# Six quads with seven block products in a joint pair, low halves in place, and the first block sum made by an adding transfer

## The chip, the cores and the metric

The kernel runs on one core of one Trainium2 chip. The metric is the time of one execution in microseconds (us); lower is better. Engines are named as in the profile: PE (TensorE, matmuls), PEld (its weight loads), DVE (VectorE), ACT (ScalarE), POOL (GpSimd) and SP (SyncE, which here only issues transfers).

## What is computed

One layer of an encoder over 256 tokens of width 4096, in float32 with tight accuracy:

```python
h = rms_norm(x, norm_g[i])
x = x + windowed_gqa(h, attn_w_in[j], q_g, k_g, sink, w_out)       # 8 key/value heads, 4 queries each
x = per_layer_embed(x, p[i], ple_norm_g[i], ple_w_gate[i], ple_w_proj[i])
...
def windowed_gqa(h, w_in, q_g, k_g, sink, w_out):
    u = h @ w_in                                                   # 4096 x 10240
    q, k, v, z = jnp.split(u, [Q_W, Q_W + KV_W, Q_W + 2 * KV_W], axis=-1)
    ...
    return (o * jax.nn.silu(z)) @ w_out
```

The change touches the part of `h @ w_in` that makes the queries of head group c+1 and the gate z of group c, which the kernel computes together, while the attention of group c runs between the products.

## The kernel before

**Products in two halves.** A float32 matmul is made of three matmuls in a reduced format: with every operand split as top half plus low half, low weights x top activations, top x top, and top weights x low activations are added in PSUM. So a weight block that lands in SBUF is first rounded by ACT into its top half (a `hi`), then DVE subtracts the top half from the block and writes the low half (a `lo`), and then PE runs three matmuls of 512 columns for each block product.

**Stages.** Keys, values and the first queries (to 225 us in the trace); then seven *joint pairs* c = 0..6; then the last gate columns; then the output projection and the per-layer gate, in four pairs each (from 939 us). The change is in the joint pairs and in what hands over to and from them; the later stages only get new names for their buffers.

**A joint pair** multiplies all 4096 rows of two 512-column blocks of `w_in` (queries of group c+1, gate of group c). The rows are taken as 16 *quads* of 256, in the order of the table `JOINT`. A dense quad is two *units* h = 0, 1 with four block products each (2 token blocks x 2 column blocks), so 12 matmuls a unit and 24 a quad. Four quads (`JOINT_SEVEN`) are multiplied with seven block products in place of eight (a Strassen/Winograd scheme): four units, 21 matmuls. For those DVE first makes sums of the weight blocks (`joint_sums_1`, `joint_sums_2`: one instruction of 1024 elements a partition and two of 512) and ACT and DVE split the sums like blocks. The combinations of the activations (`ext_at`) are made once before. Four banks (`JP1, JP5, JP6, JP7`) hold the products that are shared; `joint_p1` (ACT) and `joint_products_added` (four DVE instructions) combine them at the end of the pair.

**What sets the order.** Each engine runs its own list in order; semaphores join the lists. `joint_pair` of each engine walks the units of a pair; in ACT's list a unit is its `hi`, in DVE's its `lo`, in PE's its matmuls. The steps of the attention are put between units by `attention(c, unit)`. PE waits for `lo_done` of a unit and counts `pe_half` up behind its last matmul; `pe_half` is what frees buffers.

**Buffers.** A block lands in one of three *sets* of two slots (`raw` 0-1, `raw` 2-3 and a place in `stage`); SP issues the load of a quad into its set as soon as DVE has written the low halves of the set's last quad (`raw_free`, waiting on `lo_done`). The low halves of before lie in other slots (`slots`), and so do the top halves.

Of the kernel before, what the change touches and what calls it, by code (L numbers as in the profile page):

```python
# [40 lines left out]
P = 128  # L41
# [4 lines left out]
N = 512  # L46
# [51 lines left out]
JOINT = (0, 1, 2, 3, 4, 5, 7, 6, 9, 8, 11, 10, 13, 12, 14, 15)  # L98
JOINT_SEVEN = (6, 8, 10, 12)
JOINT_SETS = (4, 0, 2, 4, 0, 2, 0, 4, 0, 2, 0, 4, 0, 2, 0, 2)  # L100
JOINT_LOADS = (0, 1, 2, 3, 4, 5, 7, 6, 9, 8, 11, 10, 13, 12, 14, 15)
BLOCK_STEP = 11
JP1, JP6, JP5, JP7 = 6, 4, 5, 7
J_FIRST_SUMS = 17
# [3 lines left out]
class Joint:  # L108
# [32 lines left out]
def joint_plan(first):  # L141

    slot_free = [-RING + k + 1 for k in range(RING)] + [-5, -3]
    raw_free = [-RING + k + 1 for k in range(RING)] + [None, None]
    for turn in range(1 if first else 2):
        quads, unit, nth = [], 0, 0
        for pos, i in enumerate(JOINT):
            seven = i in JOINT_SEVEN
            if seven:
                slots = (4, 2, 3, 0)  # L150
            elif pos < 7:
                slots = (2, 3) if pos % 2 else (0, 1)
            else:
                slots = {QUADS - 1: (4, 5), QUADS - 2: (1, 2)}.get(pos, (1, 5))
            q = Joint(pos, i, seven, unit, JOINT_SETS[pos], slots, first, nth)
            nth += seven
            q.slot_free = tuple(slot_free[k] for k in slots)
            for h, k in enumerate(slots):
                slot_free[k] = unit + (q.units if q.by_tile else h + 1)
# [12 lines left out]
    return quads, slot_free


J_FIRST, J_NEXT = joint_plan(True)[0], joint_plan(False)[0]
J_UNITS = sum(q.units for q in J_NEXT)
J_SLOT_FREE = joint_plan(False)[1]
J_LOADS = {k: sum(q.raw == k for q in J_NEXT) for k in (0, 2, RING)}
# [80 lines left out]
def plan():  # L259
# [43 lines left out]
    for _, kind, q in events:  # L303
# [3 lines left out]
        if free[STAGE] is None or q.pair == 0 and (STAGE, q.stage) not in used:  # L307
            free[STAGE] = (stage_from, stage_from)
        if free[SUMS] is None or q.pair == 0 and (SUMS, q.stage) not in used:
            free[SUMS] = (sums_from, sums_from)  # L310
        if kind:
            k = min(range(6), key=lambda k: (free[k][1], k != SUMS))
# [16 lines left out]
def encoder_layer(nc, x, xT, pT, norm_gT, w_in, q_gT, k_gT, sink, w_out, ple_gT, w_gate, w_proj, out):  # L329
# [4 lines left out]
    with ctx:  # L334
# [76 lines left out]
        moved_at = {6: (hi_flat[:, 0:512], hi_flat[:, 512:1024]), 8: (hi_flat[:, 2048:2560], lo_flat[:, 384:896])}  # L411
        ext_first = ext_arena[:, :, :].rearrange("q a n -> q (a n)")[:, 1280:2048]
# [163 lines left out]
        def _(sp):  # L576
# [41 lines left out]
            def load_joint(c, q, moved):  # L618

                for h in range(2):  # L620
# [3 lines left out]
                    dst = joint_raw(q.raw, moved)[:, h, :]  # L624
# [22 lines left out]
            for i in range(HALVES):  # L647
                sp.wait_ge(lo_done, U_LAST + i - (RING - 1))
# [87 lines left out]
        def _(pool):  # L736
# [32 lines left out]
            with pool.Fori(0, N_KV - 1) as c:  # L769
                group(c)  # L770
# [1771 lines left out]
```

## Time and profile before

| what | value |
|---|---|
| median of 3 runs | 1631.75 us (1631.04 to 1632.74) |
| the profiled execution | 1631.17 us, its span 1629.4 us |
| busy in the span | PE 99%, DVE 84%, ACT 60%, POOL 2% |
| one joint pair (six windows from 321.4 us on) | 93.6 or 93.7 us, in which PE is busy throughout, DVE 72.5 to 76.0, ACT 55.9 to 57.0 |
| all seven pairs | about 657 us of the 1629 |

The span reaches from the first to the last instruction; the time of an execution is 1.8 us longer than the span here. PE's matmuls overlap: each is shown for about 0.39 us, but one starts every 0.227 us, so the cost of a matmul is the distance of two starts. DVE's and ACT's instructions overlap their neighbours by some 0.09 us too.

### The profile page before, as it was taken

The page shows a single profiled execution, that of the slowest core. Times are in us where ns is not written, and L with a number is a line of the kernel's source. Part 1 is how long each engine was busy: PE and PEld are TensorE (multiplying, and loading weights), DVE is VectorE, ACT ScalarE, POOL GpSimd, SP SyncE. Part 2 cuts the span into 40 slices and gives each one's busy share as a digit, 9 for nine tenths or more (in the row PEclk, how much of TensorE's full clock was granted, in tenths as well). Part 3 has the DMA queues.
Part 4 walks back from the last instruction along what each step waited for, and adds up shares of the span by engine and source line. Part 5 has one row for each costly group of instructions (what it writes and reads, how often), then busy time and mean ns, then how long its engine had stood idle before and what let it go on. Part 6 is the DMA issues. An engine that isn't in the chain of part 4 may idle for free.

```text
span 1629.4 us, 21698 instructions
## 1 busy us (share of the span) xinstructions
PE 1620.5 (99%) x7494; PEld 1350.4 (83%) x7494; DVE 1363.0 (84%) x1698; ACT 978.4 (60%) x1392; POOL 32.4 (2%) x30
## 2 busy tenths in 40 slices
PE   9999999999999999999999999999999999999998
PEld 7888888888888888888888888888888888888887
DVE  6778867778787877868787789999989978999999
ACT  6654555556665665656666655656665756666664
POOL 1010000000000000000000000000000000000000
PEclk9999999999999999999999999999999999999999
DMA  8766665646556564755555576667676666757664
GB/s 310 220 183 187 200 214 161 206 141 219 166 162 191 172 200 145 221 163 183 179 154 181 187 219 218 235 194 258 196 256 206 228 211 184 252 187 238 224 207 130
DMA packets 132751, 325.39 MB, mean 200 GB/s; under 512 B 10560, under 2 KB 15168, under 8 KB 132672
## 3 DMA queue, kind: packets, MB, share of 16 engines
q1 hardware_dynamic: 130720, 320.64, 61.2%
q0 software_dynamic: 816, 3.15, 1.1%
q8 instruction: 46, 0.75, 0.2%
q10 hardware_dynamic: 1136, 0.57, 0.1%
q14 instruction: 33, 0.27, 0.1%
HBM read 315.93 MB, written 8.39 MB: 199 GB/s over the span
## 4 chain that ended last, share of the span: by engine, by line
PE 93%; DVE 5%; issue 1%; ACT 1%; DMA 0%; SPq 0%; DVEq 0%; ACTq 0%
PE bank L2290 12%; PE bank L2293 12%; PE bank L2292 12%; PE bank L2397 12%; PE bank L2399 12%; PE bank L2400 12%; PE bank L2087 3%; PE bank L2088 3%; PE bank L2089 3%; PE bank L2161 2%; PE bank L2162 2%; PE bank L2163 2%; PE bank L2224 1%; PE bank L2142 1%; DVE raw_lo L1764 1%
## 5 line engine op out<-in xcount | busy, mean ns | idle before, releaser
L2290 PE MATMUL bank<-w_lo,aT_hi 128*128 128x512 f32 x588 | 231.0, 393 | 0.0
L2293 PE MATMUL bank<-w_hi,aT_lo 128*128 128x512 f32 x588 | 229.2, 390 | 0.0
L2292 PE MATMUL bank<-w_hi,aT_hi 128*128 128x512 f32 x588 | 229.0, 389 | 0.0
L1455 DVE TENSOR_TENSOR w_lo<-weights,w_hi 128x1024 fp32r<-128x1024 f32 x119 | 145.4, 1222 | 86.8 <-ACT w_hi L862 86.8
L2399 PE MATMUL bank<-w_hi,aT_hi 128*128 128x512 f32 x454 | 176.7, 389 | 0.0
L2400 PE MATMUL bank<-w_hi,aT_lo 128*128 128x512 f32 x454 | 176.7, 389 | 0.0
L862 ACT ACTIVATE w_hi<-weights 128x1024 fp32r<-128x1024 f32 x119 | 125.5, 1055 | 68.1 <-PE bank L2293 65.3
L983 ACT ACTIVATE w_hi<-weights 128x1024 fp32r<-128x1024 f32 (+1 forms) x134 | 126.9, 982 | 55.0 <-PE bank L2400 28.6
L2293 PEld LDWEIGHTS bank<-w_hi,aT_lo 128*128 128x128 f32 x588 | 110.4, 188 | 23.4
L2290 PEld LDWEIGHTS bank<-w_lo,aT_hi 128*128 128x128 f32 x588 | 110.5, 188 | 22.5 <-DVE w_lo L1455 0.2
L2292 PEld LDWEIGHTS bank<-w_hi,aT_hi 128*128 128x128 f32 x588 | 110.5, 188 | 21.6
L2397 PE MATMUL bank<-raw_lo,aT_hi 128*128 128x512 f32 x316 | 123.6, 391 | 0.3 <-DVE raw_lo L1764 0.3
L2397 PE MATMUL bank<-w_lo,aT_hi 128*128 128x512 f32 x294 | 115.1, 391 | 0.8 <-DVE w_lo L1764 0.5
L1315 DVE TENSOR_TENSOR w_lo<-weights,w_hi 128x1024 fp32r<-128x1024 f32 x68 | 82.9, 1222 | 31.4 <-ACT w_hi L789 30.9
L789 ACT ACTIVATE w_hi<-weights 128x1024 fp32r<-128x1024 f32 x68 | 71.8, 1057 | 55.8 <-PE bank L2163 24.5
L2400 PEld LDWEIGHTS bank<-w_hi,aT_lo 128*128 128x128 f32 x454 | 85.2, 188 | 17.7
L2399 PEld LDWEIGHTS bank<-w_hi,aT_hi 128*128 128x128 f32 x454 | 85.3, 188 | 17.4
L1764 DVE TENSOR_TENSOR raw_lo<-weights,w_hi 128x1024 fp32r<-128x1024 f32 (+1 forms) x78 | 85.2, 1104 | 5.8 <-ACT w_hi L983 4.0
L2087 PE MATMUL bank<-w_lo,aT_hi 128*128 128x512 f32 x216 | 84.7, 392 | 0.0
L2088 PE MATMUL bank<-w_hi,aT_hi 128*128 128x512 f32 x216 | 84.2, 390 | 0.0
L2089 PE MATMUL bank<-w_hi,aT_lo 128*128 128x512 f32 x216 | 84.1, 389 | 0.0
L862 ACT ACTIVATE w_hi<-stage 128x1024 fp32r<-128x1024 f32 x42 | 44.4, 1057 | 49.1 <-PE bank L2293 44.6
(503 smaller groups left out, 3974.5 us busy)
## 6 DMA issues: line engine op xcount, KB each, us to landing
weights<-in_w_in_dram SPq DMA_DIRECT2D x262, 512.0 KB, 3.8
weights<-in_w_gate_dram SPq DMA_DIRECT2D x106, 512.0 KB, 4.7
weights<-in_w_out_dram SPq DMA_DIRECT2D x102, 512.0 KB, 4.5
stage<-in_w_in_dram SPq DMA_DIRECT2D x56, 512.0 KB, 3.7
stage<-in_w_out_dram SPq DMA_DIRECT2D x26, 512.0 KB, 4.7
stage<-in_w_gate_dram SPq DMA_DIRECT2D x22, 512.0 KB, 4.8
arena<-in_x_dram SPq DMA_DIRECT2D x4, 1024.0 KB, 6.3
out_dram<-arena SPq DMA_DIRECT2D x4, 1024.0 KB, 5.1
```

The lines of the kernel that those rows point to most:

```text
L862: nc.scalar.activation(dst[:, 0:N] if q.seven and h == 0 else dst, src, ACT.Copy).then_inc(hi_done, 1)
L983: nc.scalar.activation(unit_hi(q, h)[:, cols], unit_src(q, h)[:, cols], ACT.Copy).then_inc(hi_done, 1)
L1455: nc.vector.tensor_tensor(dst, src, top, ALU.subtract).then_inc(lo_done, 1)
L2087: nc.tensor.matmul(outs[t][:, :], ahi, wlo, start=first and jj == 0, stop=False)
L2088: nc.tensor.matmul(outs[t][:, :], ahi, whi, start=False, stop=False)
L2089: last = nc.tensor.matmul(outs[t][:, :], alo, whi, start=False, stop=final and jj == 1)
L2290: nc.tensor.matmul(ps, ahi, wlo, start=touched[k] == 0, stop=False)
L2292: nc.tensor.matmul(ps, ahi, whi, start=False, stop=False)
L2293: return nc.tensor.matmul(ps, alo, whi, start=False, stop=touched[k] == J_TOTAL[k])
L2397: nc.tensor.matmul(ps, ahi, wlo, start=touched[k] == 0, stop=False)
L2399: nc.tensor.matmul(ps, ahi, whi, start=False, stop=False)
L2400: return nc.tensor.matmul(ps, alo, whi, start=False, stop=touched[k] == total[k])
```

## The change

1. `JOINT_SEVEN` grows from 4 quads to 6 (rows 2, 4, 6, 8, 10, 12), and `JOINT` is reordered: quads 2, 4, 8, 12 now stand directly behind each other (positions 7 to 10), quads 6 and 10 at positions 12 and 13. A pair has 44 units in place of 40.
2. The low halves are written in place: `raw_lo` and `w_lo` lie at the addresses of `raw` and `low_raw`, and `joint_low` now writes each low half over the block it came from. There are five sets (`LOW_A` .. `LOW_SUMS`), named per quad by `JOINT_LOW`, and per sum by `JOINT_SUMS`. A set is free when PE has multiplied it (`low_free`, `sums_free`, waiting on `pe_half`).
3. The first block sum (left upper plus right upper block) is made by a transfer that adds: POOL waits for the quad's first load and issues `dma_start(..., accum_op=ALU.add)` of 128x512 onto it (`add_right`, `joint_added`). DVE's sums are then one instruction of 512 and one of 1024. Which product has which sign, and the order of a quad's units (6, 6, 3, 6 matmuls; before 3, 6, 6, 6), change with the scheme.
4. `joint_p1` and `joint_products_added` move from the last units of a pair to unit 0 of the next; the gate sums move from unit 2 to unit 0; the next keys' split moves from units 22/23 to 38 (ACT) and 40 (DVE). Scores of the first token block move from PE's unit 2 to 3.
5. In the first pair ACT copies the combinations of quads 2 and 4 (`place_combinations`).

```diff
-JOINT = (0, 1, 2, 3, 4, 5, 7, 6, 9, 8, 11, 10, 13, 12, 14, 15)
-JOINT_SEVEN = (6, 8, 10, 12)
+JOINT = (0, 1, 9, 13, 11, 5, 7, 2, 4, 8, 12, 3, 6, 10, 14, 15)
+JOINT_SEVEN = (2, 4, 6, 8, 10, 12)
+JOINT_LOW = (0, 1, 3, 0, 2, 3, 0, 1, 2, 0, 1, 2, 3, 1, 2, 3)
+JOINT_TOP = (0, 1, 3, 0, 1, 2, 0, 2, 3, 2, 1, 2, 3, 2, 3, 2)
+JOINT_SUMS = (4, 3, 4, 0, 0, 4)
+J_SUMS_AT = ((1, 1), (3, 3), (2, 2), (1, 1), (1, 1), (1, 1))
...
+                k = JOINT_SUMS[q.nth]
+                q.sums, q.sums_free, q.sums_opens = k, low_free[k][1], k == LOW_SUMS and k not in used
+                low_free[k] = (q.unit + 4, q.unit + 4)
...
+                low_free[k] = (q.unit + (2 if q.by_tile else 1), q.unit + 2)
...
             def load_joint(c, q, moved):
                 for h in range(2):
-                    if q.raw_free[h] is not None:
-                        sp.wait_ge(lo_done, c * J_UNITS + (U_PAIR + q.raw_free[h]))
+                    if first and q.low in (LOW_A, LOW_B):
+                        sp.wait_ge(lo_done, U_PAIR + q.low_free[h])
+                    else:
+                        sp.wait_ge(pe_half, c * J_UNITS + (U_PAIR + q.low_free[h]))
...
+            def add_right(c, q, moved):
+                (j, _), _ = q.parts(0)
+                pool.wait_ge(joint_in[q.low][0], joint_landed(c, q))
+                src = w_in[j * P:(j + 1) * P, bass.ds(c * N + (N + BLOCK_STEP * N), N)]
+                pool.dma_start(joint_raw(q.low, moved)[:, 0, 0:N], src, accum_op=ALU.add).then_inc(joint_added[q.low], 16)
...
             def joint_lo(c, q, h, moved):
                 dve.wait_ge(hi_done, c * J_UNITS + (U_PAIR + q.unit + h + 1))
+                if q.seven and h == 0:
+                    dve.wait_ge(joint_sums, c * J_SUMS + (2 * q.nth + 2))
...
             def joint_sums_1(c, q, moved):
+                dve.wait_ge(joint_added[q.low], joint_whole(c, q))
+                dve.wait_ge(joint_in[q.low][1], joint_landed(c, q))
+                if q.sums_opens:
                     dve.wait_ge(probs_tp, c * 2 + 2)
                 else:
-                    dve.wait_ge(lo_done, c * J_UNITS + (U_PAIR + before.unit + 4))
+                    dve.wait_ge(pe_half, c * J_UNITS + (U_PAIR + q.sums_free))
+                nc.vector.tensor_tensor(sums[:, 0, :], b[:, 2, :], b[:, 0, :], ALU.subtract).then_inc(joint_sums, 1)
             def joint_sums_2(c, q, moved):
+                nc.vector.tensor_tensor(sums[:, 1:3, :], right, sums[:, 0:1, :].to_broadcast([P, 2, N]), ALU.add)\
                   .then_inc(joint_sums, 1)
...
-                steps = (((JP1, a_tile(2 * i, 0)),),
-                         ((0, ext7(i, 2, moved)), (2, a_tile(2 * i + 1, 0))),
-                         ((JP6, ext7(i, 0, moved)), (JP5, ext7(i, 3, moved))),
-                         ((JP7, ext7(i, 1, moved)), (3, a_tile(2 * i + 1, 1))))[h]
+                steps = (((JP5, ext_joint(i, 3, moved)), (JP1, a_tile(2 * i, 0))),
+                         ((0, ext_joint(i, 2, moved)), (2, a_tile(2 * i + 1, 0))),
+                         ((3, a_tile(2 * i + 1, 1)),),
+                         ((JP6, ext_joint(i, 0, moved)), (JP7, ext_joint(i, 1, moved))))[h]
```

What the tables make of the places, for a pair after the first (worked through from the new `joint_plan`):

| position | quad | units | set | load waits for PE's unit | set of its sums, free behind unit | sums stand in DVE's list behind `lo` of |
|---|---|---|---|---|---|---|
| 7 | 2, seven | 14-17 | B | 7 (behind the load of position 6) | SUMS, free | 13 |
| 8 | 4, seven | 18-21 | C | 8, 9 | STAGE, 11 | 15 |
| 9 | 8, seven | 22-25 | A | 12, 13 | SUMS, 17 | 20 |
| 10 | 12, seven | 26-29 | B | 14, 15 | A, 23 | 25 |
| 11 | 3, dense | 30, 31 | C | 18, 19 | | |
| 12 | 6, seven | 32-35 | STAGE | 21 | A, 29 | 31 |
| 13 | 10, seven | 36-39 | B | 26, 27 | SUMS, 25 | 35 |
| 14, 15 | dense, by token block | 40-43 | C, STAGE | 30 to 33 | | |

How the lists move is seen at three places. First, DVE in a pair before, from the sums of the fourth seven quad (`arena<-weights`) to its last `lo`:

```order
L1467 TENSOR_TENSOR arena<-weights 128x1024 [waits lo_done,raw_in3,raw_in2]
L1447 REGISTER_ALU
L1455 TENSOR_TENSOR PT_lo<-weights,PT_hi 128x1024 [waits hi_done]
L1474 REGISTER_ALU
L1475 TENSOR_TENSOR arena<-weights,arena 128x512 [waits joint_sums]
L1476 REGISTER_ALU
L1477 TENSOR_TENSOR arena<-weights,arena 128x512 [waits joint_sums]
L1447 REGISTER_ALU
L1455 TENSOR_TENSOR qT_lo<-weights,qT_hi 128x512 [waits hi_done]
L1447 REGISTER_ALU
L1455 TENSOR_TENSOR w_lo<-weights,w_hi 128x1024 [waits hi_done]
```

And DVE in the changed kernel, from the sums of the fourth seven quad (position 10, `weights<-weights`, into set A) to its `lo` of units 26 to 28 (`raw_lo<-weights`):

```order
L1585 REGISTER_ALU [waits joint_added1]
L1591 TENSOR_TENSOR weights<-weights 128x512 [waits pe_half,raw_in3]
L1597 REGISTER_ALU
L1598 TENSOR_TENSOR weights<-weights 128x1024 [waits joint_sums]
L1569 REGISTER_ALU
L1571 REGISTER_ALU [waits hi_done]
L1575 TENSOR_TENSOR raw_lo<-weights,w_hi 128x1024 [waits joint_sums]
L1569 REGISTER_ALU
L1575 TENSOR_TENSOR raw_lo<-weights,w_hi 128x1024 [waits hi_done]
L1569 REGISTER_ALU
L1575 TENSOR_TENSOR raw_lo<-weights,w_hi 128x512 [waits hi_done]
```

The sums waited for DVE's own `lo_done` and for loads; now the first of them waits for PE (`pe_half`) and for the adding transfer, and the quad's first `lo` waits for the sums, since it overwrites a block that they read. Second, the end of a pair on DVE, in the changed kernel, from `lo` of unit 39 to that of unit 43:

```order
L1575 TENSOR_TENSOR arena_mid<-arena,w_hi 128x1024 [waits hi_done]
L1569 REGISTER_ALU
L1575 TENSOR_TENSOR w_lo<-weights,PT_hi 128x1024 [waits hi_done]
L1684 ISA [waits kv_hi]
L1684 TENSOR_TENSOR kc_lo<-arena,kc_hi 128x256
L1686 ISA
L1686 TENSOR_TENSOR vc_lo<-arena,vc_hi 128x256
L1569 REGISTER_ALU
L1575 TENSOR_TENSOR w_lo<-weights,PT_lo 128x1024 [waits hi_done]
L1569 REGISTER_ALU
L1575 TENSOR_TENSOR wp_lo<-stage,qT_hi 128x1024 [waits hi_done]
L1569 REGISTER_ALU
```

The split of the next keys and values (`kc_lo`, `vc_lo`) now stands between the `lo` of units 40 and 41, and the four `joint_products_added` that closed a pair are gone from here. Third, POOL's list, which in a pair before held one small instruction (`rstd`), in the loop of the changed kernel:

```order
L862 TENSOR_TENSOR rstd<-ssq,mhalf 128x8
L867 ISA
L869 ISA
L869 DMA weights<-in_w_in_dram 128x512
L867 REGISTER_ALU
L869 ISA
L869 DMA weights<-in_w_in_dram 128x512
```

Each of the six `add_right` is a wait for a load and then a transfer that POOL issues; two of the six are shown.

## Rows read from the trace of the kernel before

**Rows 1.** The page's busy line, and its costliest PE group with idle time before it.
```profile
PE 1620.5 (99%) x7494; PEld 1350.4 (83%) x7494; DVE 1363.0 (84%) x1698; ACT 978.4 (60%) x1392; POOL 32.4 (2%) x30
L2290 PE MATMUL bank<-w_lo,aT_hi 128*128 128x512 f32 x588 | 231.0, 393 | 0.0
```
**Rows 2.** Busy time by stretch: start:end, length, then each engine (instructions), clock, DMA, GB/s.
```profile
227.00:321.40 94.40, 93.87 (x439) 78.01 (x438) 73.96 (x95) 54.91 (x101) 1.64 (x1) 1.00 0.61 190
321.40:415.00 93.60, 93.60 (x443) 78.22 (x441) 74.14 (x101) 55.86 (x90) 1.64 (x1) 1.00 0.59 180
...
1280.00:1629.00 349.00, 344.37 (x1527) 284.85 (x1526) 315.77 (x353) 213.16 (x260) 5.41 (x4) 1.00 0.66 210
```
**Rows 3.** Timeline where one pair ends and the next begins: start, length, instruction.
```profile
411.90 0.39 PE L2293 MATMUL bank<-PT_hi,aT_lo 128*128 128x512 f32 x1
...
412.13 0.39 PE L2290 MATMUL bank<-w_lo,aT_hi 128*128 128x512 f32 x1
...
412.44 0.69 DVE L1513 TENSOR_TENSOR arena<-bank,arena 128x512 f32<-128x512 f32 x1 [1.79 <-PE bank L2293]
...
412.81 0.39 PE L2290 MATMUL bank<-w_lo,aT_hi 128*128 128x512 f32 x1
```
**Rows 4.** DVE's timeline over the sums and `lo` of a seven quad.
```profile
376.39 0.42 DVE L1559 TENSOR_TENSOR kc_lo<-arena,kc_hi 128x256 fp32r<-128x256 f32 x1
376.73 0.42 DVE L1561 TENSOR_TENSOR vc_lo<-arena,vc_hi 128x256 fp32r<-128x256 f32 x1
377.06 1.22 DVE L1455 TENSOR_TENSOR w_lo<-weights,w_hi 128x1024 fp32r<-128x1024 f32 x1
...
379.33 1.22 DVE L1455 TENSOR_TENSOR PT_lo<-weights,PT_hi 128x1024 fp32r<-128x1024 f32 x1
380.47 0.68 DVE L1475 TENSOR_TENSOR arena<-stage,arena 128x512 f32<-128x512 f32 x1
381.19 0.69 DVE L1477 TENSOR_TENSOR arena<-stage,arena 128x512 f32<-128x512 f32 x1
381.80 0.68 DVE L1455 TENSOR_TENSOR qT_lo<-stage,qT_hi 128x512 fp32r<-128x512 f32 x1
382.40 1.22 DVE L1455 TENSOR_TENSOR w_lo<-stage,w_hi 128x1024 fp32r<-128x1024 f32 x1
```
**Rows 5.** Timeline at 1278 us, where PE waits for a `lo` of DVE.
```profile
1278.21 1.22 DVE L1764 TENSOR_TENSOR raw_lo<-weights,w_hi 128x1024 fp32r<-128x1024 f32 x1
...
1279.48 0.50 PE L2397 MATMUL bank<-raw_lo,aT_hi 128*128 128x512 f32 x1 [0.33 <-DVE raw_lo L1764]
...
1279.81 0.40 PE L2399 MATMUL bank<-w_hi,aT_hi 128*128 128x512 f32 x1
1280.05 0.40 PE L2400 MATMUL bank<-w_hi,aT_lo 128*128 128x512 f32 x1
```
**Rows 6.** POOL's transfers in line L777: issue times in ns, then landing.
```profile
L777 POOL DMA_DIRECT2D out_dram<-arena x3: 1203/1203/1398, 1376.8 to 1550.5; - x3
DMA to landing us min/median/max: 8.3/8.4/8.4
```
**Rows 7.** Transfers of SP by the page: times issued, KB each, median us to landing.
```profile
weights<-in_w_in_dram SPq DMA_DIRECT2D x262, 512.0 KB, 3.8
out_dram<-arena SPq DMA_DIRECT2D x4, 1024.0 KB, 5.1
weights<-in_w_in_dram SPq DMA_DIRECT2D x3, 256.0 KB, 4.2
out_dram<-arena SPq DMA_DIRECT2D x3, 256.0 KB, 2.0
```
**Rows 8.** ACT's timeline in the same seven quad: the `hi` of a block.
```profile
378.30 1.06 ACT L862 ACTIVATE w_hi<-stage 128x1024 fp32r<-128x1024 f32 x1 [0.46 <-PE bank L2293]
```
**Rows 9.** Waits at the pairs' edges: who for whom, us in total, times, longest.
```profile
SPq L645 <- ACT ext_lo L823: 11.1, 1, 11.1
PE bank L2210 <- DVE qT_lo L1612: 0.5, 1, 0.5
```

More of the change, by code:

```diff
@@ L138, in parts, with joint_plan @@
         return [(2 * self.i + h, 0), (2 * self.i + h, 1)]
[L141 to L145, printed above, removed]
+def joint_plan(turns):
+    top_free = [(-3, -2), (-1, 0), (-5, -5), (-3, -3)]
+    low_free = [(-3, -2), (-1, 0), (-3, -2), (0, 0), (0, 0)]
+    for turn in range(turns):
         quads, unit, nth = [], 0, 0
         for pos, i in enumerate(JOINT):
[L148 to L159, printed above, removed]
+            q = Joint(pos, i, i in JOINT_SEVEN, unit, turns == 1, nth, JOINT_LOW[pos])
+            nth += q.seven
@@ L175 @@
-J_FIRST, J_NEXT = joint_plan(True)[0], joint_plan(False)[0]
-J_UNITS = sum(q.units for q in J_NEXT)
-J_SLOT_FREE = joint_plan(False)[1]
-J_LOADS = {k: sum(q.raw == k for q in J_NEXT) for k in (0, 2, RING)}
+        used = set()
+        for q in quads:
+            for part in range(q.units // 2):
+                k = JOINT_SUMS_TOP[q.nth] if part else JOINT_TOP[q.pos]
+                opens = (k == TOP_Q or k == TOP_P and q.unit > STEPS_PE["probs0"]) and k not in used
+                if k == TOP_Q or q.unit > STEPS_PE["probs0"]:
+                    used.add(k)
+                if part == 0:
+                    q.top, q.top_free, q.top_opens = k, top_free[k], opens
+                else:
+                    q.sums_top, q.sums_top_free, q.sums_top_opens = k, top_free[k], opens
+                top_free[k] = (q.unit + 4, q.unit + 3) if part else (q.unit + (2 if q.by_tile else 1), q.unit + 2)
@@ new lines, in joint_plan @@
+        top_free = [tuple(f - unit for f in t) for t in top_free]
+        low_free = [tuple(f - unit for f in t) for t in low_free]
+    return quads, top_free, low_free
+J_FIRST = joint_plan(1)[0]
+J_NEXT, J_TOP_FREE, J_LOW_FREE = joint_plan(2)
+J_UNITS = sum(q.units for q in J_NEXT)
+J_LOADS = [sum(q.low == k for q in J_NEXT) for k in range(4)]
+J_LAST = [q for q in J_NEXT if q.seven][-1]
+J_SUMS_LAST = ([q for q in J_NEXT if q.seven and q.sums == LOW_SUMS] or [J_LAST])[-1]
+J_ADDED = [sum(q.low == k and q.seven for q in J_NEXT) for k in range(4)]
@@ L179, with joint_sums_schedule @@
+J_SUMS = 2 * len(JOINT_SEVEN)
+def joint_sums_schedule():
+    at = {}
+    for q in J_NEXT:
+        if q.seven:
+            for step, ahead in enumerate(J_SUMS_AT[q.nth]):
+                at.setdefault(q.unit - ahead, []).append((step, q))
+    return at
 N_JOINT = N_KV - 1
@@ L306, in plan @@
         free = list(low_free)
[L307 to L310, printed above, removed]
+        if free[SET_STAGE] is None or q.pair == 0 and (SET_STAGE, q.stage) not in used:
+            free[SET_STAGE] = (stage_from, stage_from)
+        if free[SET_SUMS] is None or q.pair == 0 and (SET_SUMS, q.stage) not in used:
+            free[SET_SUMS] = (sums_from, sums_from)
         if kind:
[L312 removed]
+            k = min(range(6), key=lambda k: (free[k][1], k != SET_SUMS))
             q.sums, q.sums_free = k, low_free[k][1] if low_free[k] else 0
@@ L1681, in gated_outputs, with attention @@
                 last.then_inc(go_T, 1)
-            def attention(c, unit, first):
-                if unit == 0:
+            def attention(c, unit, first, at):
+                if unit == at["products"] and not first:
+                    joint_products_added(c - 1)
+                if unit == at["queries"]:
                     if first:
@@ L1724, in joint_pair @@
                 for q in quads:
-                    ahead = quads[q.pos + 1] if q.pos + 1 < QUADS and quads[q.pos + 1].seven else None
                     for h in range(q.units):
```

361 lines of the change are left out of this document (212 added, 149 removed).

## The prediction

> **What bounds the kernel now.** The busy line comes first: PE is busy for 1620.5 of 1629.4 us, and its costliest groups show no idle time before them [rows 1]. The view by stretch says the same of the joint pairs alone: a window of 93.60 us holds 93.60 us of PE, with DVE at 74 and ACT at 56 [rows 2]. So inside a pair matmuls set the time, and a matmul less is worth its whole distance to the next one. The timeline gives that distance: three matmuls from 412.13 to 412.81, 0.227 us each [rows 3]. DVE, at 79% of a pair, is the engine to watch: whatever makes a `lo` late stops PE, and DVE's list now has more in it.
>
> **What is removed.** Two more seven quads in a pair take away 2 x 3 matmuls: 6 x 0.227 = 1.36 us a pair, 42 x 0.227 = 9.5 us in seven pairs. Nothing else lies on PE, so without new waits the time would be 1631.2 - 9.5 = 1621.7.
>
> **Prices on DVE.** From its timeline over a seven quad, start to start: an instruction of 1024 costs 1.13 (379.33 to 380.47), one of 512 costs 0.60 (381.80 to 382.40), or 0.72 where the next reads its result (380.47 to 381.19); the result of 1024 is there after 1.22 [rows 4], so 1.25 where the next instruction reads it (0.03 as behind the 512s). A wake behind PE costs 0.31: PE's next matmul starts at 412.13, DVE, which waited for the one before, at 412.44 [rows 3]. From the end of a `lo` to PE: it ends at 1278.21 + 1.22 = 1279.43, and PE's second and third matmuls (1279.81, 1280.05) put the first on a steady beat at 1279.59, so 0.16 [rows 5].
>
> A seven quad now needs of DVE 3 x 1.13 + 0.60 for `lo` and 0.72 + 1.13 for sums, 5.84 us; PE needs 21 x 0.227 = 4.76. Before, each seven quad had a dense one beside it (5.44 us on PE, 2.26 on DVE), which paid the difference. Now four stand in a row, so DVE loses about 1.1 us a quad there, and the waits in its list decide whether it had that much in hand.
>
> **Where the waits bind.** I write E(n) for the moment at which PE goes on behind unit n, and follow DVE's list from each wait for PE.
>
> At position 10 the sums go into set A, which is free only behind unit 23. The chain: wake 0.31, first sum 0.72, second sum 1.25 (the next reads it), `lo` of unit 26 1.22, to PE 0.16: PE can start unit 26 at E(23) + 3.66. PE has units 24 and 25 to do till then, 9 matmuls, 2.04 us. It stops for 1.62 us. DVE isn't late for another reason: its `lo` of unit 25 is through at about E(23) - 0.3.
>
> At position 9 the sums go into the set SUMS, free behind unit 17, and stand before the `lo` of unit 21: 0.31 + 0.72 + 1.13 + 1.22 + 0.16 = 3.54 from E(17); PE has 15 matmuls, 3.40. It stops for 0.14.
>
> At position 12 the sums go into set A behind unit 29, and from there DVE has no rest to the pair's end: 0.31, sums 1.97, `lo` of 32 to 35 3.99, sums 1.97, `lo` of 36 to 39 3.99, `lo` of 40 1.13, the key split 0.67 (376.39 to 377.06 [rows 4]), `lo` of 41 1.22, to PE 0.16, together 15.41. PE has units 30 to 39, 66 matmuls, 14.96, and then takes 40 and 41 together. It stops for 0.45. The `lo` of 32 and 36 on the way are in time (36 by 0.6).
>
> Elsewhere I find more than 1 us in hand: the probabilities of the first token block are ready 2.2 us before PE's unit 9, those of the second 6 us before unit 14; the sums at position 7 wait for ACT's copy of the probabilities, not for PE's set, and end 5 us early. ACT has three more `hi` of 1024 a pair, 3.2 us at 1.06 each [rows 8], and with 59 of 94 us stays below 65%. The moved products (2.8 us on DVE) and query sums run while PE multiplies units 40 to 43 and end 3.5 us before the next pair starts.
>
> The three stops make 2.21 us a pair, against 1.36 saved: 0.85 us lost, 6.0 in seven pairs.
>
> **The adding transfer.** No row shows one. Nearest: POOL's own transfers of 1 MB take 1.2 to 1.4 us to issue and 8.4 to land [rows 6], where SP's of the same size and direction take 5.1, and SP's of 256 KB, the size here, 2.0 to 4.2 [rows 7]. So a price lies between 2.0 and 8.4. Scaling 2.0 by 8.4/5.1 gives 3.3, adding the difference 5.3; I take 4.3. It is hidden if it fits: for position 9 the load goes out at E(12) and takes 3.8 [rows 7] and some 0.4 of wakes, and the sums can start at E(12) + 39 matmuls + 0.31 = 9.15 anyway; that leaves 4.95. At position 13 it is 5.5, at 10 and 12 over 7. At 4.3 it costs nothing; at 8.4 it adds 3.45 before unit 21 and 2.3 before unit 36, 5.75 a pair, 40 us. The Trainium skill, "DMA: Bandwidth & Descriptors", section "Anatomy of one DMA — SWDGE (gpsimd) path", fits 2.0 us plus bytes over 436 GB/s, 2.6 us for 256 KB by estimate, which would leave the sum as it is; for 1 MB it gives 4.4 where the row has 8.4, so the trace disagrees and the row decides. POOL has nothing queued behind the transfers but the next one and a `rstd` of the next pair.
>
> **The edges.** The first pair's stop of 0.5 before the scores [rows 9] goes, as they come a unit later. Between pairs 3 and 4 SP waits for ACT's move of combinations (11.1 us before [rows 9]), which waits for the key split that is now at the pair's end: the next loads go out some 10 us before the pair starts, and `lo`, products and query sums behind them end about 0.5 late. The last chunk's first low half waits for unit 41, and its query sums end 0.3 late. Together +0.3; bounds -0.5 and +2.
>
> **Sum.** 1631.2 + 6.0 + 0.3 = 1637.5 for a run like the profiled one; the median of the runs is 0.6 above it, so 1638.
>
> **Rivals.**
> *Hand-overs at their floor.* If wakes and hand-overs cost nothing and DVE's instructions follow at 0.60 and 1.13, the chain at unit 26 is 2.95, the stop 0.91, and the other two vanish: 0.45 us gained a pair, 3.2 in all, 1628.5. It turns at 1.36 us of stops a pair, and faster by over 0.2% (3.3 us; I take 0.2% as what a measurement of this kernel tells from no change) needs under 0.89. For it: 0.31 and 0.16 each come from one place. Against it: DVE's own 2.95 are firm. If the wait at unit 26 binds not at all, the time goes on to 1622.
> *The adding transfer is late.* Over 5.5 us it delays the sums at positions 9 and 13: 1642 at 5.5, 1645 at 6, 1678 at 8.4. For it: POOL's 8.4 against SP's 5.1. Against it: a quarter of the bytes, and POOL issues in 1.2 us while DVE is busy 316 of 349 us [rows 2, 6]. The Trainium skill, "SBUF — State Buffer", section "Who interferes with whom", says that descriptor generation by GpSimd can starve beside DVE; the 1.2 us show none of it, which is why this rival stays small.
> *About the same.* Stops of 0.9 to 1.8 us a pair: 1628.5 to 1635.
>
> **Chances.** The forecast (stops of 1.8 to 2.8, 1635 to 1642) 0.55; the late transfer 0.13; about the same 0.17; faster 0.15. So slower 0.68, same 0.17, faster 0.15. The range from 1628 to 1648 leaves out about 0.1 below and 0.08 above; the forecast's own range is 1635 to 1642.
>
> **What the profile would show.** Right: a pair of about 94.4 us; PE idle some 1.6 us before the `lo` product of unit 26 (`raw_lo`, released by DVE), seven times, and about 0.45 before unit 40; the sums of line L1591 at position 10 released by PE; adding transfers landing in 3 to 5 us. Wrong in size: other lengths at these places. Wrong in kind: pairs at 92.2 us with no stop, or POOL's landing as what the sums wait for, or a stop at a pair's start behind the moved products.

## The result, and the profile of the changed kernel

The changed kernel takes 1655.5 us (median of 4 runs, 1654.2 to 1657.2) against 1631.6 for the kernel before: a ratio of 1.0147, with a 95% interval of 1.0131 to 1.0162. Slower was forecast, but 1638 and not 1655; the range ended at 1648.

The page of the changed kernel: its busy line, the two DMA queues that carry the weights (packets, MB, share of 16 engines' time), the chain of work that ended last (share of the span by engine), and the transfers into the low sets (times issued, KB each, median us to landing).

```profile
PE 1627.6 (98%) x7452; PEld 1347.7 (81%) x7452; DVE 1399.8 (85%) x1726; ACT 1001.6 (61%) x1424; POOL 73.1 (4%) x72
...
q1 hardware_dynamic: 130720, 320.64, 59.0%
q0 software_dynamic: 6864, 14.16, 5.6%
...
PE 83%; DVE 10%; issue 3%; DMA 3%; ACT 1%; DVEq 0%; SPq 0%; POOLq 0%; ACTq 0%
...
weights<-in_w_in_dram SPq DMA_DIRECT2D x262, 512.0 KB, 4.4
weights<-in_w_in_dram POOLq DMA_DIRECT2D x35, 256.0 KB, 4.3
stage<-in_w_in_dram POOLq DMA_DIRECT2D x7, 256.0 KB, 4.2
```

The chain of the kernel before:

```profile
PE 93%; DVE 5%; issue 1%; ACT 1%; DMA 0%; SPq 0%; DVEq 0%; ACTq 0%
```

DVE has gone from 5% to 10% of the chain, and DMA from nothing to 3%. Beside [rows 1], 42 matmuls are gone and yet PE's busy time is 7 us longer: some matmuls are slower. The adding transfers land in 4.3 us, as assumed, but SP's loads of weights have gone from 3.8 to 4.4 [rows 7].

The waits show where PE stops and what DVE waits for ahead of it (who, for whom, us in total, times, longest).

```profile
PE bank L2413 <- DVE raw_lo L1575: 15.7, 8, 3.5
DVE weights L1591 <- PE bank L2416: 9.4, 7, 2.8
DVE weights L1591 <- DMA weights<-in_w_in_dram: 8.0, 4, 2.7
```

PE's row is the stop before unit 26, seven of its eight times. Of DVE's rows the first mixes two places: three of its seven waits are sums of position 10 that waited about 0.5 us for set A, the other four (1.7 to 2.8 us) are sums of position 12, which also go into set A, in the pairs with the long stops. The second row is position 10 alone. So the sums before unit 26 waited for set A in three pairs, as forecast, and for the adding transfer in four. By pair, PE goes on 2.6, 3.7, 1.5, 1.5, 3.0, 1.5 and 2.9 us later than its beat of 0.227 would have it; 1.62 was forecast for each. The pair with the longest stop, on the timelines of SP, POOL and DVE (start, length, instruction, idle time before it):

```profile
372.11 0.37 SPq L726 DMA_DIRECT2D weights<-in_w_in_dram  x1
...
370.83 0.85 POOL L869 DMA_DIRECT2D weights<-in_w_in_dram  x1 [10.30 <-DMA weights<-in_w_in_dram]
378.62 0.85 POOL L869 DMA_DIRECT2D weights<-in_w_in_dram  x1 [6.95 <-DMA weights<-in_w_in_dram]
...
380.87 1.88 DVE L1575 TENSOR_TENSOR arena_mid<-arena,w_hi 128x512 fp32r<-128x512 f32 x2
385.44 0.69 DVE L1591 TENSOR_TENSOR weights<-weights 128x512 f32<-128x512 f32 x1 [2.69 <-DMA weights<-in_w_in_dram]
```

The load of position 10 goes out at 372.11, right behind unit 14, as planned. POOL issues the transfer at 378.62, 6.5 us later and not 4.2 (3.8 to the landing and 0.4 of wakes), and DVE waits for the transfer until 385.44, another 6.8 and not 4.3. In the seven pairs it is 5.2 to 6.5 us from load to transfer, and where DVE waits for the transfer another 6.1 to 6.8. Together they have some 11.2 us before set A is free.

PE over the same place, and then windows of 5 us in this pair and in the next one (PE's busy time and matmuls, granted clock, DMA share, GB/s):

```profile
384.77 0.39 PE L2416 MATMUL bank<-w_hi,ext_stage 128*128 128x512 f32 x1
388.71 0.50 PE L2413 MATMUL bank<-raw_lo,ext_arena 128*128 128x512 f32 x1 [3.55 <-DVE raw_lo L1575]
...
389.68 0.63 PE L2413 MATMUL bank<-raw_lo,aT_hi 128*128 128x512 f32 x1
390.11 0.63 PE L2415 MATMUL bank<-w_hi,aT_hi 128*128 128x512 f32 x1
390.54 0.63 PE L2416 MATMUL bank<-w_hi,aT_lo 128*128 128x512 f32 x1
...
385.00:390.00 5.00, 1.45 (x5) 0.93 0.55 143
390.00:395.00 5.00, 5.00 (x18) 0.73 0.57 141
395.00:400.00 5.00, 5.00 (x24) 1.00 0.75 165
480.00:485.00 5.00, 3.66 (x17) 1.00 0.81 305
485.00:490.00 5.00, 5.00 (x22) 1.00 0.70 138
```

Behind the stop, matmuls start 0.43 us apart, not 0.227: the granted clock has gone from 1.00 (2.4 GHz) to half, the lower of its two levels (1.2 GHz), and comes back some 4 us later. This happens in exactly the four pairs with stops of 2.6 us and more; behind the three of 1.5 the clock stays at 1.00, as in the last two windows. It costs 1.7, 1.6, 2.7 and 1.5 us, 7.5 in all, beside the stops themselves.

### The profile page after: what moved, and what is told of

It is laid out like the page before. It is cut to its first block, busy times and chain, and to the rows that moved or that the text cites. A ratio compares the mean times of both kernels' runs of the same rounds, so it can differ in the third digit from the quotient of the medians.

```text
span 1655.5 us, 21905 instructions
## 1 busy us (share of the span) xinstructions
PE 1627.6 (98%) x7452; PEld 1347.7 (81%) x7452; DVE 1399.8 (85%) x1726; ACT 1001.6 (61%) x1424; POOL 73.1 (4%) x72
## 3 DMA queue, kind: packets, MB, share of 16 engines
q1 hardware_dynamic: 130720, 320.64, 59.0%
## 4 chain that ended last, share of the span: by engine, by line
PE 83%; DVE 10%; issue 3%; DMA 3%; ACT 1%; DVEq 0%; SPq 0%; POOLq 0%; ACTq 0%
PE bank L2523 12%; PE bank L2526 11%; PE bank L2525 11%; PE bank L2413 9%; PE bank L2416 9%; PE bank L2415 9%; DMA weights<-in_w_in_dram 3%; PE bank L2208 3%; PE bank L2209 3%; PE bank L2210 3%; PE bank L2282 2%; PE bank L2283 2%; PE bank L2284 2%; DVE raw_lo L1575 2%; DVE weights L1598 1%
## 5 line engine op out<-in xcount | busy, mean ns | idle before, releaser
L2526 PE MATMUL bank<-w_hi,aT_lo 128*128 128x512 f32 x454 | 176.7, 389 | 0.0
L2525 PE MATMUL bank<-w_hi,aT_hi 128*128 128x512 f32 x454 | 176.7, 389 | 0.0
L1102 ACT ACTIVATE w_hi<-weights 128x1024 fp32r<-128x1024 f32 (+1 forms) x134 | 126.9, 982 | 54.8 <-PE bank L2526 28.1
L981 ACT ACTIVATE w_hi<-weights 128x1024 fp32r<-128x1024 f32 (+1 forms) x112 | 108.4, 999 | 44.1 <-DMA weights<-in_w_in_dram 28.7
L2416 PE MATMUL bank<-w_hi,aT_lo 128*128 128x512 f32 x336 | 132.5, 394 | 0.0
L2415 PE MATMUL bank<-w_hi,aT_hi 128*128 128x512 f32 x336 | 132.3, 394 | 0.0
L2523 PE MATMUL bank<-raw_lo,aT_hi 128*128 128x512 f32 x316 | 123.6, 391 | 0.4 <-DVE raw_lo L1885 0.3
L2413 PE MATMUL bank<-raw_lo,aT_hi 128*128 128x512 f32 x294 | 117.7, 400 | 0.8 <-DVE arena L1627 0.8
L2523 PE MATMUL bank<-w_lo,aT_hi 128*128 128x512 f32 x294 | 115.1, 391 | 0.8 <-DVE w_lo L1885 0.5
L1575 DVE TENSOR_TENSOR raw_lo<-weights,w_hi 128x1024 fp32r<-128x1024 f32 (+1 forms) x98 | 107.4, 1142 | 5.6 <-ACT w_hi L981 5.3
L1437 DVE TENSOR_TENSOR w_lo<-weights,w_hi 128x1024 fp32r<-128x1024 f32 x68 | 83.0, 1222 | 31.8 <-ACT w_hi L901 31.3
L901 ACT ACTIVATE w_hi<-weights 128x1024 fp32r<-128x1024 f32 x68 | 71.9, 1057 | 56.5 <-PE bank L2284 26.3
L2526 PEld LDWEIGHTS bank<-w_hi,aT_lo 128*128 128x128 f32 x454 | 85.2, 188 | 17.8
L1885 DVE TENSOR_TENSOR raw_lo<-weights,w_hi 128x1024 fp32r<-128x1024 f32 (+1 forms) x78 | 85.2, 1104 | 9.0 <-ACT w_hi L1102 6.9
L2208 PE MATMUL bank<-w_lo,aT_hi 128*128 128x512 f32 x216 | 84.8, 393 | 0.0
L2209 PE MATMUL bank<-w_hi,aT_hi 128*128 128x512 f32 x216 | 84.2, 390 | 0.0
L2210 PE MATMUL bank<-w_hi,aT_lo 128*128 128x512 f32 x216 | 84.1, 390 | 0.0
L2416 PEld LDWEIGHTS bank<-w_hi,aT_lo 128*128 128x128 f32 x336 | 64.0, 191 | 13.9
L2413 PE MATMUL bank<-w_lo,aT_hi 128*128 128x512 f32 x182 | 71.6, 393 | 2.3 <-DVE w_lo L1575 2.3
L2523 PEld LDWEIGHTS bank<-raw_lo,aT_hi 128*128 128x128 f32 x316 | 59.3, 188 | 13.8 <-DVE raw_lo L1885 1.8
```

Of the source, the lines that this page charges most:

```text
L981: nc.scalar.activation(joint_top(q, h)[:, cols], joint_raw(low, moved)[:, u, cols], ACT.Copy)\
L1102: nc.scalar.activation(unit_hi(q, h)[:, cols], unit_src(q, h)[:, cols], ACT.Copy).then_inc(hi_done, 1)
L1575: nc.vector.tensor_tensor(joint_low(low, u, moved)[:, cols], joint_raw(low, moved)[:, u, cols], joint_top(q, h)[:, cols].bitcast(F32), ALU ...
L2208: nc.tensor.matmul(outs[t][:, :], ahi, wlo, start=first and jj == 0, stop=False)
L2209: nc.tensor.matmul(outs[t][:, :], ahi, whi, start=False, stop=False)
L2210: last = nc.tensor.matmul(outs[t][:, :], alo, whi, start=False, stop=final and jj == 1)
```

## Experiments

**1. The set of the sums.** The first suspect was the wait that the forecast rested on.

```
-JOINT_LOW = (0, 1, 3, 0, 2, 3, 0, 1, 2, 0, 1, 2, 3, 1, 2, 3)
-JOINT_SUMS = (4, 3, 4, 0, 0, 4)
+JOINT_LOW = (0, 1, 3, 0, 2, 3, 0, 1, 2, 0, 1, 2, 0, 1, 2, 3)
+JOINT_SUMS = (4, 3, 4, 3, 3, 4)
```

> The sums of position 10 are written into the staging set, which is free behind unit 21, where they had to wait for unit 23; position 12 loads into set A and puts its sums into the staging set instead. The adding transfers stay. Theory 1 (the stop at unit 26 is set by the landing of the adding transfer in four pairs, and by DVE's own list plus about 0.55 us of waiting for set A in the other three): 3 x 0.55 = 1.7 us less, about 1653.8, and the granted clock still falls behind unit 26 in some pairs. Theory 2 (the set that is free too late is the whole stop, and the late landings only coincide with it): all seven stops and the half clock behind four of them go, 16.7 + 8.0 us less, about 1631.

1658.4 us (1.0154, 1.0136 to 1.0172). With set A out of the way DVE waits for the transfer of position 10 in six pairs of seven, and the stops at unit 26 are 2.1 to 3.7 us:

```profile
DVE stage L1591 <- DMA weights<-in_w_in_dram: 11.8, 6, 2.7
```

Theory 2 falls. The new sets cost something elsewhere too: the stop at the move between pairs 3 and 4 is 2.9 us here, 1.0 in the changed kernel.

**2. No adding transfers.** 

```
 def joint_pair(c, moved):
     group(c)
-    for q in joint_quads(c):
-        if q.seven:
-            add_right(c, q, moved)
```

ACT and DVE wait for the load instead (those lines are left out here), and the first block sum lacks its second addend.

> The six adding transfers of a pair are left out (the first block sum then lacks its second addend); all waits for DVE, the sets and the matmuls stay. Theory 1 (the transfers crowd the DMA engines in the row of four seven quads, land late at position 10, and the longer stop halves TensorE's clock for some 4 us): every pair becomes like the undisturbed one of 94.6 us, the landing of the weights goes back from 4.4 towards 3.8 us, the granted clock stays at 1.00 in the pairs, 1639 to 1641 us. Theory 2 (the chain on DVE and the sets, with the transfer a bystander): 1652 to 1656.

1639.1 us (1.0047, 1.0030 to 1.0064): theory 1. The clock is 1.00 in every pair, and every stop at unit 26 is like this one (PE's timeline), 1.52 to 1.60 late, with DVE waiting for PE alone:

```profile
475.31 0.39 PE L2411 MATMUL bank<-w_hi,ext_stage 128*128 128x512 f32 x1
477.06 0.50 PE L2408 MATMUL bank<-raw_lo,ext_arena 128*128 128x512 f32 x1 [1.36 <-DVE raw_lo L1570]
...
DVE weights L1586 <- PE bank L2411: 3.4, 7, 0.5
```

So the transfers cost 16.4 us, and all the rest of the change lands 1 us above the 1638 that were forecast.

**3. Plain transfers.** Is it the adding, or POOL's queue?

```
-pool.dma_start(joint_raw(q.low, moved)[:, 0, 0:N], src, accum_op=ALU.add).then_inc(joint_added[q.low], 16)
+pool.dma_start(joint_raw(q.low, moved)[:, 0, 0:N], src).then_inc(joint_added[q.low], 16)
```

> The adding transfer becomes a plain one of the same bytes from the same queue (it overwrites the block where it should add to it). If the adding is what makes it dear on the DMA engines (by the page's queue shares 0.147 MB per us where SP's plain loads move 0.328): POOL's queue share falls from 5.6 to about 3%, its landing to 3 us or less, and the time to 1640 to 1645. If the software queue makes it dear whatever it carries: landing stays at 4.3 us, and the time within 3 us of 1655.

1639.8 us (1.0052, 1.0035 to 1.0068): it is the adding. The page of the kernel before, and then of this one:

```profile
q0 software_dynamic: 816, 3.15, 1.1%
```

```profile
q0 software_dynamic: 4176, 14.16, 3.3%
...
weights<-in_w_in_dram POOLq DMA_DIRECT2D x35, 256.0 KB, 3.6
stage<-in_w_in_dram POOLq DMA_DIRECT2D x7, 256.0 KB, 2.9
```

The 42 transfers carry 11.0 MB. Adding, they hold the engines for 5.6% of 1655.5 less the 1.1% of 1629.4 that were there before, 74.8 us, 1.78 each; plain, for 3.3% of 1637.2 less the same, 36.1 us, 0.86 each. Adding doubles it, and takes 144 packets a transfer where plain takes 80. The Trainium skill, "Collectives: The Full Stack", section "The bandwidth ceiling: the fold count and why AG ≠ RS ≠ AR", says of ReduceScatter that its adds make it about half as fast as AllGather's copies, because each add reads two sources, and not because adding itself takes time. The trace agrees with the factor, 1.78 against 0.86; that the second read is the reason here no run shows.

**4. GpSimd adds.** 

```
...
-pool.dma_start(joint_raw(q.low, moved)[:, 0, 0:N], src, accum_op=ALU.add).then_inc(joint_added[q.low], 16)
+left, right = (joint_raw(q.low, moved)[:, 0, k * N:(k + 1) * N] for k in range(2))
+pool.tensor_tensor(left, left, right, ALU.add).then_inc(joint_added[q.low], 1)
```

> GpSimd makes the block sum itself with a tensor_tensor of 128x512 in place, from the two blocks that the load has already brought; no adding transfer. Nearest row: GpSimd's tensor_scalar on 128x384 takes 1.40 us, so 1.9 us at least, perhaps 4 for two inputs. Theory 1 (DMA crowding and late landing were the trouble): as without the transfers, 1639 to 1642. Rival (the late sum is only the price of doing it off DVE, whoever does it; or GpSimd's reads slow DVE): DVE's 1024s rise above 1.13 us or the sum is late again, 1650 or more.

1663.7 us (1.0195, 1.0178 to 1.0212): the rival. The sum is made in 1.3 to 2.4 us, but DVE pays for it. POOL and DVE on the timeline:

```profile
377.74 1.45 POOL L868 TENSOR_TENSOR weights<-weights 128x512 f32<-128x512 f32 x1 [3.27 <-DMA weights<-in_w_in_dram]
...
377.34 0.69 DVE L1590 TENSOR_TENSOR arena<-weights 128x512 f32<-128x512 f32 x1
378.06 2.21 DVE L1597 TENSOR_TENSOR arena<-weights,arena 128x1024 f32<-128x1024 f32 x1
380.19 1.21 DVE L1574 TENSOR_TENSOR wp_lo<-stage,w_hi 128x1024 fp32r<-128x1024 f32 x1
```

DVE's 1024 beside it takes 2.21 where it takes 1.23 alone; over the kernel DVE's busy time rises by 36 us (1399.8 to 1435.8), 0.86 for each of 42 adds. The stops at unit 26 are 2.4 to 2.5 us in six pairs, with no DMA wait in them, and another of about 1.0 stands before unit 21 in every pair. The Trainium skill, "SBUF — State Buffer", section "Who interferes with whom", says that a DVE instruction with two SBUF inputs contends with a GpSimd instruction that reads SBUF. The trace agrees, with those 0.98 us.

**5. Who crowds the transfer?** First suspect: the loads of position 12, which go out while it runs. Here they wait for unit 24 and not for unit 21.

```
+quads[12].low_free = (25, 25)
```

> The two loads of position 12 go out behind unit 24 and not behind unit 21, some 2.7 us later, so that the adding transfer of position 10 no longer shares the DMA engines with them. If those two loads are what makes it late: at position 10 it lands about 2 us sooner in the pairs where it was late, the stops at unit 26 go back to 1.5 to 2 us, the clock stays up, and the time falls to 1641 to 1647, less what a late load of position 12 costs before units 32 and 36. If the lateness comes from the load and the adding transfers before it (the load of position 10 took 6.5 us in the second pair before it could be added to): the stops stay at 2.5 to 3.7 and the time within 4 us of 1655.

1657.9 us (1.0157, 1.0140 to 1.0174). With position 12 held back, the load of position 10 still takes 4.8 to 6.4 us and its transfer 5.9 to 7.0 where DVE waits for it, in six pairs of seven. My suspicion falls, by these lengths and not by the time, which also holds new stops of 1.3 to 1.8 us before unit 36 in three pairs. The loads of position 11, which go out some 5 and 6 us behind that of position 10, were not held back.

Next the transfers themselves: adding at position 10 alone, and adding everywhere but there.

```
-pool.dma_start(joint_raw(q.low, moved)[:, 0, 0:N], src, accum_op=ALU.add).then_inc(joint_added[q.low], 16)
+kind = {'accum_op': ALU.add} if q.pos == 10 else {}
+pool.dma_start(joint_raw(q.low, moved)[:, 0, 0:N], src, **kind).then_inc(joint_added[q.low], 16)
```

The second of the two has `!=` in place of `==`.

> Of the six transfers of a pair only that of position 10 adds; the other five are plain ones of the same bytes (their block sums then lack an addend). If the adding transfers before it crowd the load of position 10: that load takes 4 to 5.2 us as with all six plain, and not 5.2 to 6.5; its transfer, with about 6.2 us until the sums want it, is in time in most pairs, the stops at unit 26 are 1.5 us, and the time is 1640 to 1644. If position 10 is late by its own transfer alone: landings of 6 us and more, stops of 2.5 us and longer as in the change, half clock behind some of them, 1650 to 1656.

> The reverse: the transfer of position 10 is plain (its block sum lacks an addend), the other five add. If position 10 is the place where it is decided: its load may still take 5.2 to 6.5 us, but the plain transfer lands within 4 and the sums wait for PE: stops of 1.5 us at unit 26, clock at 1.00, 1640 to 1644. If the other five cost the pairs as much elsewhere (before units 21, 32, 36): 1646 or more.

Alone at position 10: 1643.7 us (1639.1 to 1645.1; 1.0073, 1.0058 to 1.0088). Its profiled execution (span 1637.4) has the load back at 4.3 to 5.1 us, the transfer in time in all seven pairs and stops of 1.5, so it lost nothing. The other three runs, which were not profiled, took some 5 us more, at a granted clock of 0.998 or 0.999 over the run where the profiled one has 1.000: stops that brought the clock down are likely there, but not shown. Everywhere but there: 1644.5 us (1.0078, 1.0062 to 1.0093); the load takes 5.0 to 6.5 us again, and in five pairs even the plain transfer comes late:

```profile
DVE weights L1592 <- DMA weights<-in_w_in_dram: 4.4, 5, 0.9
```

So position 10 is late by two things in sequence: its load is slowed by the adding transfers of the quads ahead of it, and its own transfer is slow. By the medians either alone costs about 5 us, both together 16; with both, the stops are longer and the clock fell in four pairs of the profiled execution, against one without position 10's adding and none with it alone.

**6. Stops without the adding transfers.** DVE repeats an instruction of 512 once, twice or three times ahead of the sums of position 10, with no adding transfers.

```
+if q.pos == 10:
+    for k in range(3 if moved else 1 if isinstance(c, int) else 2):
+        nc.vector.tensor_tensor(sums[:, k + 1, :], b[:, 2, :], b[:, 0, :], ALU.add)
```

> As without the adding transfers (the first block sum lacks its second addend), but DVE does 1, 2 or 3 more instructions of 512 before the sums of position 10: 1 in the first pair, 2 in the next three, 3 in the last three, so that the stops at unit 26 are made by DVE alone: about 2.1, 2.7 and 3.3 us. If the stop itself brings TensorE's clock down: it stays at 1.00 behind 2.1, and falls to half for some 4 us behind 3.3, with 1.7 to 2.4 us lost there in addition to the stop; 2.7 lies between. The time would be 1639.1 + 0.6 + 3 x 1.2 + 3 x 1.8 + 3 to 6 x 2 = 1655 to 1661. If the clock fell because of the DMA traffic or the transfers: it stays at 1.00 in all pairs, 1648.7.

1654.7 us (1.0140, 1.0123 to 1.0157). The clock falls without any adding transfer, but not by length alone: behind the 2.2 it fell, behind the three of 2.7 once, behind the three of 3.3 twice. Two equal stops, PE's restart and the windows behind it (start:end, length, then PE, PEld, DVE, ACT, POOL, clock, DMA, GB/s):

```profile
676.80 0.50 PE L2411 MATMUL bank<-raw_lo,ext_arena 128*128 128x512 f32 x1 [3.17 <-DVE raw_lo L1570]
...
774.86 0.50 PE L2411 MATMUL bank<-raw_lo,ext_arena 128*128 128x512 f32 x1 [3.17 <-DVE raw_lo L1570]
...
678.00:680.00 2.00, 2.00 (x7) 1.52 (x6) 2.00 (x3) 2.00 (x4) 0.00 (x0) 0.50 0.02 4
680.00:682.00 2.00, 2.00 (x8) 1.61 (x7) 1.89 (x2) 2.00 (x3) 0.00 (x0) 0.65 0.87 258
...
776.00:778.00 2.00, 2.00 (x11) 1.62 (x10) 2.00 (x3) 2.00 (x4) 0.00 (x0) 1.00 0.19 14
778.00:780.00 2.00, 2.00 (x10) 1.67 (x9) 1.94 (x2) 2.00 (x3) 0.00 (x0) 1.00 0.75 265
```

**7. What the stop of 1.5 is made of.** Experiments 1 and 2 together: no adding transfers, and the sums in the staging set.

> Without the adding transfers (the first block sum lacks its second addend), and the sums of position 10 in the staging set, which is free behind unit 21. Theory 1 (behind set A's wait stands DVE's own list: it is through with the low half of unit 25 some 0.3 us before unit 23 ends): the stop at unit 26 shrinks from 1.52 to about 1.0 us, 7 x 0.5 less, 1635 to 1636.5. Theory 2 (set A is all of that stop): no stop there, 1628 to 1630.

Theory 1: the stop is 0.93 in six pairs and 1.06 in the first. Set A's wait is 0.6 of the 1.5; the rest is DVE's own list in a row of four seven quads. The time, 1640.6 us (1.0051, 1.0036 to 1.0066), doesn't fall: between pairs 3 and 4 a stop of 3.2 us (0.5 in experiment 2) with 1.5 us of half clock behind it takes back the 7 x 0.6. Experiment 1, with the same sets, has a stop of 2.9 at the same place. I put it down to the set of position 15, which now comes free later; that wasn't tried.

**8. Five seven quads.** Position 10 dense:

```
-JOINT_SEVEN = (2, 4, 6, 8, 10, 12)
+JOINT_SEVEN = (2, 4, 6, 8, 10)
...
```

> The quad at position 10 is multiplied dense, so five seven quads stand in rows of three and two with two dense ones between; a pair has 3 matmuls more than with six. Adding transfers as in the change. Theory 1 (six in this order leave DVE and the DMA engines nothing in hand; a dense quad gives both back): no stop at unit 26 and none before the end above 0.5 us, the clock at 1.00, a pair of 92.2 + 0.7 + 0.4 to 0.8 = 93.3 to 93.7, 1629 to 1632. If the adding transfers are late in a row of three too: stops before units 21 or 24 and 1636 or more.

1651.5 us (1.0127, 1.0110 to 1.0144): a miss. The stop at position 10 goes, but position 13, whose set comes free late, now stops PE for 1.1 to 3.2 us in six pairs, and position 14 for 0.9. Giving position 13 set A and moving the key and value splits:

> Five seven quads with the dense quad at position 10 as before, but position 13 loads into set A, free behind units 22 and 23, where it had to wait for units 26 and 27, its sums stay in their set, position 12 puts its sums into set B, and the key and value splits stand two units into the dense stretch. If the late start of load and adding transfer at position 13 was the stop before its first unit (1.1 to 3.2 us) and pushed the one before position 14 (0.9): both go, a pair of 93.0 to 93.6, 1627 to 1632. If the transfers are late wherever they stand in that stretch: 1640 or more.

1636.2 us (1.0025, 1.0015 to 1.0035): much of that, but DVE still idles for position 12's transfer. In the last version DVE itself adds at positions 7, 12 and 13; only 8 and 9 use adding transfers.

```
+ADD_AT = {7: 12, 12: 27, 13: 29}
...
+dve.wait_ge(joint_in[q.low][0], joint_landed(c, q))
+left, right = (joint_raw(q.low, moved)[:, 0, k * N:(k + 1) * N] for k in range(2))
+nc.vector.tensor_tensor(left, left, right, ALU.add).then_inc(dve_added, 1)
```

> The kernel with five seven quads and position 13 in set A, but only positions 8 and 9 keep their adding transfers; DVE adds the two blocks of positions 7, 12 and 13 itself, 0.6 to 0.7 us each, at places where it waited before (2.6 us for the probabilities, 4.7 us for the transfer of position 12). If the adding transfers are what is left of the loss: no stop at units 30 to 38, loads back to 4 to 5 us, a pair of 93.2 to 93.5, and 1628 to 1631.5, level with the kernel before or just below it. If DVE has too little in hand even there: stops before units 14, 30 or 34 and 1634 or more.

1631.1 us (0.9995, 0.9986 to 1.0004): level with the kernel before. DVE ahead of position 12, first with the transfer, then with its own add (L1604), which stand where it waited:

```profile
389.76 0.69 DVE L1591 TENSOR_TENSOR weights<-stage 128x512 f32<-128x512 f32 x1 [4.68 <-DMA stage<-in_w_in_dram]
```

```profile
380.55 0.69 DVE L1604 TENSOR_TENSOR stage<-stage 128x512 f32<-128x512 f32 x1 [0.37 <-DMA stage<-in_w_in_dram]
...
385.67 0.69 DVE L1598 TENSOR_TENSOR weights<-stage 128x512 f32<-128x512 f32 x1 [0.88 <-PE bank L2432]
```

Pairs take 93.1 to 93.3 us (the first 92.2), or 94.3 in two with one stop of about 1 us each, against 93.6 before: the saving is just about what is lost there and at the edges.

## Why the prediction was wrong

- **The step that failed** is the one that costs the adding transfer: "At position 13 it is 5.5, at 10 and 12 over 7. At 4.3 it costs nothing". The 4.3 was its median to the digit, in part by luck, as it was the middle of two guesses (3.3 and 5.3); but the room was worked out with a load of 3.8 us and each transfer by itself. At position 10 it took 5.2 to 6.5 us from load to transfer, wakes included, and in the four late pairs 6.1 to 6.8 more until DVE had the transfer, so that 8.5 us of work (3.8 + 0.4 + 4.3) became 12.2 to 13.3 there, where 11.2 were free. Experiments 2, 3, 8 and 9 show it: without the adding the time is 1639 to 1640.
- **What should have been counted is engine time.** SP's queue moves 320.64 MB in 59.0% of 1655.5 us, so the 1.05 MB of a quad hold all 16 engines for 3.2 us; with 1.78 for the adding transfer a seven quad asks for 4.98 us of them, and PE is through with it in 4.76. Plain it would be 4.06. By this estimate a row of four asks the DMA engines for more than all their time. The windows show them crowded, though not full: in the second pair 16 us within the row, and then the 14 us that hold load and transfer of position 10, first in the changed kernel and then without adding transfers (DMA share next to last). That they were the bound is thus argued; that the adding is what made position 10 late is shown by the experiments.

```profile
368.00:384.00 16.00, 16.00 (x71) 12.94 (x70) 14.04 (x15) 7.66 (x9) 1.70 (x2) 1.00 0.84 233
372.00:386.00 14.00, 13.16 (x57) 10.25 (x55) 10.67 (x11) 7.06 (x9) 0.85 (x1) 1.00 0.91 259
```

```profile
364.00:380.00 16.00, 16.00 (x72) 13.02 (x70) 14.38 (x16) 9.45 (x11) 0.00 (x0) 1.00 0.72 225
368.00:382.00 14.00, 13.07 (x57) 10.24 (x55) 12.90 (x13) 8.99 (x12) 0.00 (x0) 1.00 0.73 234
```

- **A price was at hand.** POOL's 1 MB transfers, which I called only the nearest rows, add too, and their 3.15 MB in 1.1% of 1629.4 us make 1.5 us for 256 KB, 4.7 of 4.76 a quad.
- **The late transfer was among the rivals**, with a chance of 0.13, but at positions 9 and 13 and beyond 5.5 us. It came at position 10, where I had given it the most room.
- **The clock was not in the sum.** A stop was priced at its own length. Four of the seven cost 1.5 to 2.7 us more.
- **The sum of what was missed**: the profiled execution took 1657.2 us, 19.7 above the 1637.5. Of these, 5.4 are longer stops at unit 26 (16.7 against 11.3), 7.5 the clock, 2.0 the sixth pair, where the transfer of position 7 came late and PE stopped before units 17 and 36 and longer before 21 and 40, and 0.5 the move between pairs 3 and 4 (1.0 against 0.5). Some 2 more are matmuls of 0.3 us right behind wakes. About 2 I can't place.
- **The direction wasn't luck**: without the adding transfers the kernel takes 1639.1 (experiment 2), so the forecast stops alone make it slower, by about the amount that was forecast; the other 16.4 us are the part that was missed.
- **Right** were the saving of 9.5 us, the stop at unit 26 where the transfer was in time (1.50 against 1.62), that before unit 40 (0.38 to 0.55 in six pairs, against 0.45), that before unit 21 (0.01 to 0.19 in six pairs, against 0.14), and the pair without disturbance (94.6 against 94.4). The chain behind the 1.62 held too: without set A's wait 0.93 is left, where DVE's own list gave 1.0 (experiment 7). The first pair's stop before the scores is gone.

Not tried: an adding transfer that takes its second block from SBUF, where the load has already put it.

## What to carry to other kernels

A transfer that adds cost its DMA engines twice the time of a plain one here; price it in engine time, together with the loads of the same stretch, against the time that the stretch takes, and not by its landing time beside an average load of the whole kernel. Where PE is the bound, a stop of about 2 us or more can cost another 1.5 by the clock (21 of 38 did), so several short stops can be better than one long one. An engine's free place in its own list (DVE's 0.7 us where it waited anyway) can be cheaper than moving the work to idle hardware that shares something with it.

## What the runs showed of the hardware

- **The clock behind a stop.** Over the changed kernel and the twelve experiments there are 75 places in the pairs where PE, waiting for DVE, went on 1.3 us or more behind its beat. Behind none of the 37 shorter than 1.8 us did the granted clock fall; behind 21 of the 38 others (1.87 to 3.71) it went to half. The shortest with a fall was 1.95, the longest without 3.33, so length alone doesn't decide. A fall lasted 7 to 13 matmuls at 0.43 us and cost 1.4 to 1.7 us, once 2.7.
- **Adding in a DMA**: 1.78 us of all 16 engines for 256 KB, against 0.86 plain; landing in 4.3 and 4.2 us in the median (into `weights` and into `stage`) against 3.6 and 2.9 plain, and in about 6 to 7 at position 10 where it came late.
- **GpSimd beside DVE**: an add of 128x512 on GpSimd took 1.3 to 2.4 us and kept DVE 0.86 us longer at its own work, more than the 0.7 us in which DVE makes the same sum itself.
